# First up unit as a residual term plus a scaled output term, and buffer places that join the slab ring one by one

**Profile.** How to read it: one execution, slowest core, us unless ns; L and a number is a source line. 1 busy time by engine, 2 the same in 40 slices (tenths; PEclk the granted TensorE clock), 3 DMA queues, 4 the chain that set the end, 5 groups by cost and what they waited for, 6 DMA issues and landing times. The chain is left out here.

```text
span 525.8 us, 6938 instructions; the slowest of 8 cores (519.6 to 525.8 us)
## 1 busy us (share of the span) xinstructions
PE 491.1 (93%) x2540; PEld 301.1 (57%) x2540; DVE 277.0 (53%) x495; ACT 219.0 (42%) x374; POOL 84.7 (16%) x57
## 2 busy tenths in 40 slices
PE   4799999999999999999999999989989995999994
PEld 2476556666766587587664656656779632333320
DVE  1674578457865544974548737657731253222212
ACT  3534465324334625753313338675673323322211
POOL 2031111222211131111103212133000000000000
PEclk9899999999999999999999999999999996888887
DMA  8996566764568655545679876956699599999992
GB/s 191 332 334 208 197 241 227 266 251 162 190 198 268 209 193 209 174 139 199 218 232 326 305 249 218 293 204 236 207 315 353 184 328 320 340 341 327 327 345 94
DMA packets 36147, 130.78 MB, mean 249 GB/s; under 512 B 4305, under 2 KB 4561, under 8 KB 35858
## 3 DMA queue, kind: packets, MB, share of 16 engines
q1 hardware_dynamic: 35008, 125.36, 70.8%
q10 hardware_dynamic: 1106, 4.99, 3.1%
HBM read 130.06 MB, written 0.26 MB: 248 GB/s over the span
## 5 line engine op out<-in xcount | busy, mean ns | idle before, releaser
L561 POOL TENSOR_TENSOR w_lo<-raw,w_hi 128x1024 fp32r<-128x1024 f32 x31 | 76.6, 2472 | 276.5 <-ACT w_hi L865 276.5
L598 PE MATMUL bank<-h_hi,w_hi 128*128 128x512 f32 (+1 forms) x264 | 105.2, 399 | 2.4 <-issue 2.4
L598 PE MATMUL bank<-h_lo,w_hi 128*128 128x512 f32 (+1 forms) x264 | 101.4, 384 | 0.0
L598 PE MATMUL bank<-h_hi,w_lo 128*128 128x512 f32 (+1 forms) x264 | 101.3, 384 | 0.0
L938 ACT ACTIVATE btmp<-bank 64x512 f32<-64x512 f32 x51 | 29.8, 592 | 130.6 <-PE bank L668 130.2
L668 PE MATMUL bank<-raw,own_st 128*64 128x512 f32 (+1 forms) x288 | 74.6, 604 | 0.0
L1245 DVE SCALAR_TENSOR_TENSOR cv<-xpad,cols,cv 128x512 f32<-128x512 f32 x72 | 68.1, 945 | 2.6
L598 PEld LDWEIGHTS bank<-h_hi,w_hi 128*128 128x128 f32 x264 | 49.6, 188 | 28.9 <-issue 18.8
L598 PEld LDWEIGHTS bank<-h_hi,w_lo 128*128 128x128 f32 x264 | 49.6, 188 | 10.2
L598 PEld LDWEIGHTS bank<-h_lo,w_hi 128*128 128x128 f32 x264 | 49.7, 188 | 9.3 <-issue 0.5
L1243 DVE TENSOR_SCALAR cv<-xpad,cols 128x512 f32<-128x512 f32 x24 | 15.3, 637 | 69.0 <-ACT xpad L897 63.7
(11 more groups left out here) (261 smaller groups left out, 601.7 us busy)
## 6 DMA issues: line engine op xcount, KB each, us to landing
raw<-in_stream SPq DMA_DIRECT2D x234, 512.0 KB, 7.2
h_tok<-in_x SPq DMA_DIRECT2D x4, 512.0 KB, 10.7
xt<-in_x ACTq DMA_DIRECT2D x4, 512.0 KB, 5.5
memT<-in_memT ACTq DMA_DIRECT2D x1, 1024.0 KB, 10.8
mem<-in_mem ACTq DMA_DIRECT2D x1, 1024.0 KB, 8.3
q_tok<-in_x_own ACTq DMA_DIRECT2D x1, 256.0 KB, 8.5
zg<-in_post ACTq DMA_DIRECT2D x1, 256.0 KB, 9.6
zg<-in_fpost ACTq DMA_DIRECT2D x1, 256.0 KB, 9.7
```

Source lines behind the costliest of these rows:

```text
L561: g.tensor_tensor(w_lo[SLOT[n]][:], raw[SLOT[n]][:], w_hi[ORDER[n] % HI_RING][:].bitcast(F32), ALU.subtract).then_inc(sem("lo_pool"), 1)
L598: last = mm(bank[use % 2][:, c], l[:, w], rr[:, k, c], start=k == 0 and j == 0, stop=k == KT - 1 and j == 2)
```

**Timings so far.**

| what | value |
|---|---|
| time, median of 3 runs | 531.02 us (527.11 to 542.78) |
| the profiled execution's own time | 527.58 us |
| its span, slowest core (core 1) | 525.8 us |
| spans of the 8 cores | 519.6 to 525.8 us |
| TensorE matmul busy | 491.1 us (93%) |
| VectorE, ScalarE, GpSimd busy | 277.0, 219.0, 84.7 us |
| DMA moved | 130.78 MB, mean 249 GB/s |
| mean granted clock, core 1 and core 4 | 0.959 and 0.985 |

**Reference program.**

```python
x = x + rmsnorm(merged @ w_out[l], norm_mix_post[l])
h = rmsnorm(x, norm_ffn_pre[l])
g, u = jnp.split(h @ w_ffn_up[l], 2, axis=-1)
x = x + rmsnorm((jax.nn.silu(g) * u) @ w_ffn_down[l], norm_ffn_post[l])
```

**Change tried.** The first unit of `up` is computed from two terms. The row `x2` is `x + rstd * (out * post)`, so unit 0 becomes `(x * fpre) @ W + rstd * ((out * post * fpre) @ W)`. The first term (`ux`, from the own tokens transposed in `xo`) and the second (`up 0`, from the output row transposed in `os`) use the same four slabs; `ux 0` and `ux 1` take two slabs each, and `upo` the first two slabs of the second term. VectorE then combines them into `a_up[0]`. The other ten units are as before.

The places under `V` and `AT` join the ring at five points instead of one: two after `("X", 0, 7)`, one each after `("X", 1, 1)`, `("X", 1, 3)` and `("X", 1, 5)`, and three after `("X", 1, 7)`. For this `xt`, `ht_hi` and `ht_lo` are laid out by channel tile first and `AT`, `AT_hi`, `AT_lo` by half first. The four loads of `xt`, now in pieces of 512 bytes, are all issued after `("B", "wv", 1)`; before, two of them were issued at `S` 16 and 17.

```diff
-    ("A", "S", 16), ("sT", 4), ("gsig", 4), ("gsig", 5), ("gsig", 2), ("pnorm",), ("xload", 2),
-    ("A", "S", 17), ("sY", 4), ("pT",), ("B", "gate", 3), ("ssmq", 0), ("ssmn", 0), ("xload", 3),
+    ("A", "S", 16), ("sT", 4), ("gsig", 4), ("gsig", 5), ("gsig", 2), ("pnorm",),
+    ("A", "S", 17), ("sY", 4), ("pT",), ("B", "gate", 3), ("ssmq", 0), ("ssmn", 0),
...
-    ("A", "S", 21), ("xload", 0), ("T", "xa", 0), ("sT", 6), ("B", "brxa", 0),
-    ("A", "S", 22), ("xload", 1), ("sY", 6), ...
+    ("A", "S", 21), ("xload", 0), ("xload", 1), ("T", "xa", 0), ("sT", 6), ("B", "brxa", 0),
+    ("A", "S", 22), ("xload", 2), ("xload", 3), ("sY", 6), ...
...
-    ("B", "brhg", 1), ("B", "brhg", 2), ("B", "brhg", 3), ("T", "mg", 0), ("T", "mg", 1),
+    ("B", "brhg", 1), ("B", "brhg", 2), ("B", "brhg", 3), ("T", "xo", 0), ("T", "mg", 0), ("T", "mg", 1),
     ("B", "out", 0), ("B", "out", 1), ("T", "mg", 2), ("T", "mg", 3), ("B", "out", 2), ("B", "out", 3), ("B", "out", 4),
-    ("x2",), ("T", "h2", 0),
+    ("ux", 0), ("T", "os", 0), ("T", "os", 1), ("x2",), ("ux", 1), ("upo",), ("T", "h2", 0), ("uxe",),
...
-         (None, ("X", 1, KT - 1), (("V", 0), ("V", 4), ("V", 8), ("V", 12), ("AT", 0), ("AT", 4), ("AT", 8), ("AT", 12))),
+         (None, ("X", 0, KT - 1), (("AT", 0), ("AT", 8))),
+         (None, ("X", 1, 1), (("V", 0),)),
+         (None, ("X", 1, 3), (("V", 4),)),
+         (None, ("X", 1, 5), (("V", 8),)),
+         (None, ("X", 1, 7), (("V", 12), ("AT", 4), ("AT", 12))),
...
-        xt = Region(V_AT, KI_AT)("xt", [P, TT, D])
+        xt = Region(V_AT, KI_AT)("xt", [P, KT, TT, P])
...
-                            sp.wait_ge(sem("ax"), 2 * KT)
+                            sp.wait_ge(sem("ax"), KT * step[1] + step[2] + 1)
...
+            def up_residual(part):
+                pe.wait_ge(sem("st_xo"), 1)
+                for j in (2 * part, 2 * part + 1):
+                    n = FIRST_SLAB["up", 0] + j
+                    wait_slab(n)
+                    for i in range(2):
+                        last = mm(bank[2 + UNIT["ux", 0] % 2][i * OWN:i * OWN + OWN, :], xo_st[:, 2 * j + i, :],
+                                  raw[SLOT[n]][:, i * 512:i * 512 + 512], start=j == 0, stop=j == 3)
+                last.then_inc(sem("up_x"), 1)
...
+                elif name == "xo":
+                    pe.wait_ge(sem("x_own_in"), 16)
+                    last = transposes(b, x_tok, KT)
+                elif name == "os":
+                    pe.wait_ge(sem("b_evac"), UNIT["out", c] + 1)
+                    last = transposes(b, wo, KT // 2, c * D // 2)
...
-                act.dma_start(xt[:, t, :], x_in[:, t, :]).then_inc(sem(f"xt_in{t}"), 16)
+                act.wait_ge(sem("slab_used"), LAST_SLAB["wv", 1] + 1)
+                act.dma_start(xt[:, :, t, :], x_in[:, t, :].rearrange("p (k c) -> p k c", c=P)).then_inc(sem(f"xt_in{t}"), 16)
...
+                if c == 0:
+                    dve.wait_ge(sem("b_evac"), u + 1)
+                    dve.wait_ge(sem("row_rs"), 1)
+                    STT(a_up[0][:], a_up[0][:], row_rs[:, 0:1], up_x[:], ALU.mult, ALU.add).then_inc(sem("up_0"), 1)
```

More of the change, by code:

```diff
@@ L63 @@
 for _name, _w in (("lb0", KT), ("lb1", KT), ("hg", KT), ("conv", TAPS * CONVT), ("cb", CONVT),
-                  ("ssm", INNER // P), ("mem", KT), ("fpre", KT), ("pre", KT)):
+                  ("ssm", INNER // P), ("mem", KT), ("fpre", KT), ("pre", KT), ("post", KT)):
     COLS[_name] = (_n, _w)
@@ L89 @@
     ("A", "S", 20), ("sY", 5), ("B", "wv", 1), ("T", "ssm", 0),
[1 row of a table removed]
-    ("A", "S", 22), ("xload", 1), ("sY", 6), ("merge", "brxa", 0), ("B", "brxa", 1), ("merge", "brxa", 1), ("B", "brssm", 0), ("merge", "brssm", 0),
[1 row of a table added]
+    ("A", "S", 22), ("xload", 2), ("xload", 3), ("sY", 6), ("merge", "brxa", 0), ("B", "brxa", 1), ("merge", "brxa", 1), ("B", "brssm", 0), ("merge", "brssm", 0),
     ("A", "S", 23), ("csilu", 23), ("B", "brssm", 1), ("merge", "brssm", 1),
@@ L154 @@
             UNIT[_s[1], PARTS[_s[1]][_s[2]][0]] = len(UNIT)
+    elif _s == ("ux", 0):
+        UNIT[_s] = len(UNIT)
     elif _s[0] == "B":
@@ L160 @@
 NSLABS = len(SLABS)
-T_BANK = {"C": 4, "q": 4, "hg": 4, "xq": 7, "xa": 7, "ssm": 7, "h2": 6}
+T_BANK = {"C": 4, "q": 4, "hg": 4, "xq": 7, "xa": 7, "ssm": 7, "h2": 6, "xo": 7}
 def t_bank(name, c):
     if name == "mg":
-        return 4 + c
+        return (4, 5, 6, 4)[c]
+    if name == "os":
+        return (5, 7)[c]
     return 6 + c % 2 if name == "act" else T_BANK[name]
@@ L311, in layer @@
         x_rs = r("x_rs", [P, TT])
-        m_ss = r("m_ss", [P, 2])
-        m_rs = r("m_rs", [P, 2])
+        m_sr = r("m_sr", [P, 4])
+        m_ss, m_rs = m_sr[:, 0:2], m_sr[:, 2:4]
+        post_fpre = lb_tmp
         mx = r("mx", [P, 2])
@@ L337, in layer @@
         h_tok = Region(V_AT, KI_AT)("h_tok", [P, TT, D])
-        xt = Region(V_AT, KI_AT)("xt", [P, TT, D])
-        ht_lo = Region(V_AT, KI_AT)("ht_lo", [P, TT, D], F32R)
+        xt = Region(V_AT, KI_AT)("xt", [P, KT, TT, P])
+        ht_lo = Region(V_AT, KI_AT)("ht_lo", [P, KT, TT, P], F32R)
         r = Region(KI_AT, G_AT)
@@ L346, in layer @@
         sxt = [Region(at, at + 8)(f"sxt{i}", [P, KT, GROUPS // 2, OWN]) for i, at in enumerate((ACTS + 12, KI_AT))]
-        ht_hi = Region(G_AT, G_AT + 16)("ht_hi", [P, TT, D], F32R)
+        ht_hi = Region(G_AT, G_AT + 16)("ht_hi", [P, KT, TT, P], F32R)
         r = Region(G_AT, END)
@@ L358, in layer @@
         AT_AT = (r.at - base) / KB
-        AT = r("AT", [P, TT, GROUPS, OWN])
-        AT_hi = r("AT_hi", [P, TT, GROUPS, OWN], F32R)
-        AT_lo = Region(AT_AT, AT_AT + 8)("AT_lo", [P, TT, GROUPS, OWN], F32R)
+        AT = r("AT", [P, 2, TT, GROUPS // 2, OWN])
+        AT_hi = r("AT_hi", [P, 2, TT, GROUPS // 2, OWN], F32R)
+        AT_lo = Region(AT_AT, AT_AT + 8)("AT_lo", [P, 2, TT, GROUPS // 2, OWN], F32R)
         Y_AT = (r.at - base) / KB
@@ L421, in layer @@
         sm_st = [Region(at, at + 2)(f"sm_st{i}", [P, KT, OWN]) for i, at in enumerate((C_AT, C_AT + 2.125))]
+        xo_st = Region(C_AT + 2.125, C_AT + 4.125)("xo_st", [P, KT, OWN])
+        os_st = Region(AT_AT - 2, AT_AT)("os_st", [P, KT, OWN])
         starts = {"W": W, "V": V_AT, "KI": KI_AT, "ACTS": ACTS, "HI": HI, "AT": AT_AT, "Y": Y_AT}
@@ L435, in layer @@
         wo = r("wo", [OWN, D])
-        xn2 = r("xn2", [OWN, D])
+        xn2 = r("xn2", [OWN, 512])
+        up_x = r("up_x", [OWN, 512])
         a_up = [r(f"a_up{i}", [OWN, 512]) for i in range(2)]
@@ L563, in _ @@
             for i in range(4):
-                h = slice(2 * i, 2 * i + 2)
+                half, h = i // 2, slice(i % 2 * 2, i % 2 * 2 + 2)
                 pool.wait_ge(sem("AT_hi"), i + 1)
-                g.tensor_tensor(AT_lo[:, :, h, :], AT[:, :, h, :], AT_hi[:, :, h, :].bitcast(F32),
+                g.tensor_tensor(AT_lo[:, half, :, h, :], AT[:, half, :, h, :], AT_hi[:, half, :, h, :].bitcast(F32),
                                 ALU.subtract).then_inc(sem("AT_lo"), 1)
@@ L608, in scores_by_tokens @@
                 wait(pe, "a_evac", use - 1)
-                w, hs = slice(k * P, (k + 1) * P), slice(4 * half, 4 * half + 4)
                 for t in range(TT):
                     for j, (l, rr) in enumerate(((ht_hi, AT_hi), (ht_hi, AT_lo), (ht_lo, AT_hi))):
-                        last = mm(bank[use % 2][:, 0:4 * OWN], l[:, t, w], rr[:, t, hs, :].rearrange("p h t -> p (h t)"),
+                        last = mm(bank[use % 2][:, 0:4 * OWN], l[:, k, t, :], rr[:, half, t].rearrange("p h t -> p (h t)"),
                                   start=t == 0 and j == 0, stop=t == TT - 1 and j == 2)
@@ L644, in products @@
                              i, j == 0, j == 3) for i in range(2)]
+                if (kind, c) == ("up", 0):
+                    return [(UNIT["up", 0], os_st[:, 2 * j + i, :], ("st_os", j // 2 + 1), i * 512, 512, 0,
+                             i, j == 0, j == 3) for i in range(2)]
                 name, ns, k0, ready = ST_OF[kind], slabs_of(kind, c), 2 * j, 1
@@ L654, in own_tokens @@
                     return
+                if (kind, c) == ("up", 0) and slabs is None:
+                    slabs = (2, 3)
                 for j in slabs or range(slabs_of(kind, c)):
@@ L836, in qk_transposes, with up_residual_unit @@
                 transposes(6, qk_tok[h % 2], KT).then_inc(sem("small"), 1)
-            do = {"A": all_tokens, "B": own_tokens, "T": token_to_channel, "norm": norm_transposes, "dt": dt_product, "dtT": dt_transposes,
+            def up_residual_unit(part):
+                if part == 0:
+                    wait(pe, "b_evac", UNIT["ux", 0] - 1)
+                up_residual(part)
+            do = {"ux": up_residual_unit, "upo": lambda: own_tokens("up", 0, (0, 1)),
+                  "A": all_tokens, "B": own_tokens, "T": token_to_channel, "norm": norm_transposes, "dt": dt_product, "dtT": dt_transposes,
```

(63 more changed lines are left out.)

**Predicted.** The prediction took TensorE (core 1, clock 0.81) and the weight stream (core 4) to bound the end side by side. The residual term's 3 to 4 us and the hole's 5.5 us became 4.5 us off: 526.0 us, range 520.0 to 531.0.

**Effect.** The kernel now needs 1.1% less time.

| | before | after |
|---|---|---|
| median time, 20 runs each | 530.86 us | 522.94 us |
| lowest time | 525.89 us | 520.90 us |
| ratio, 95% interval | | 0.9893 [0.9864, 0.9921] |
| profiled execution, its own time | 527.58 us | 527.42 us |
| its spans, cores 0 to 7 | 520.6 525.8 520.0 522.8 525.3 520.3 522.7 519.6 | 516.4 518.8 525.7 525.4 516.4 519.3 518.2 520.2 |

The ratio compares fast executions alone, those in which no die was slowed by more than 1% by a low clock, while the medians in the table take in all twenty. So the change is 1.07% faster (0.79 to 1.36%), about 5.6 us. The profiled execution after hides it: cores 2 and 3 have clock 0.81 from some point between 370 and 380 us to the end, and they alone end at 525 us; the other six end at 516.4 to 520.2 us. So core 1 is read here for what the change does, and core 2 for what a low clock does to it.

What follows compares the result with a forecast made beforehand.

Steps and rivals of the forecast that it cites:

- the residual term: First up unit in two terms, core 1: TensorE gains net about 2 us, 3 to 4 us with vanished slab waits.
- Two limits side by side: Last 100 us: core 1 at clock 0.81 keeps TensorE busy, core 4 waits for bytes; both end within 0.5 us.
- The hole: Weight stream before the last scores-by-tokens step ends: 5.5 us lost on core 1; closing it ends byte-bound cores that much earlier.
- The sum: Whole kernel, set by the slowest core: 3 to 5.5 us off, taken as 4.5 us, giving 526.0 us from 531.02.
- The way to the other side: Mid-kernel: four token loads in one block hold up the stream and the limiter starts earlier, giving 534 us.

**Why the prediction was right.**

The main cause first. The change is 5.6 us faster mainly because it closes a hole in the weight stream; 4.7 us come by that alone. Before, eight buffer places joined the ring together when the last scores-by-tokens step was over, and in the 18 us around that moment the eight cores moved 238 GB/s where they can move 335, a loss of 5.2 us. In the change it no longer stops, with the DMA share near 1.00 from there until the last slab lands, and on cores at full clock the last slab sets the end. With the places joining one by one and the residual term left out, the kernel ran at ratio 0.9911 [0.9883, 0.9940]; with the residual term and the places still joining together, at 0.9992 [0.9977, 1.0007]; with the first `up` unit as before and the places joining even later, so that 1.9 us more of stream were lost, at 1.0034, 1.8 us slower.

Point by point:

- **Two limits side by side.** The forecast read one core at clock 0.81 as bound by TensorE and another at 1.00 as bound by bytes. Both readings hold, though on the first core too the last wait was for a slab, landed at 511.2 us, with 7.6 us of matmuls behind it. In the profile after, the six cores at full clock wait for slabs and end by 520.2 us, and the two at 0.81 have TensorE busy 52.00 of 52 us from 453 to 505 us and end at 525.4 and 525.7. The kernel with the places joining one by one and no residual term shows it best: against the kernel before on the same chip, cores with a mean clock above 0.975 ended 5.9 us earlier (median 522.7 to 516.8 us), those near 0.96 only 2.7 us earlier (522.8 to 520.1). But the two are not equally common: in eleven of the twenty executions of the change all eight cores had a clock of 0.989 or more, so the case bound by bytes is the usual one, and the sum needed its term and hardly the other.
- **The hole, put at 5.5 us.** Right in mechanism and size: 5.2 us lost on the mean of eight cores, 4.7 us of time gained by closing it alone, and 5.9 us on the cores at full clock.
- **The residual term, put at a net of about 2 us of TensorE's time plus 1 to 2 us of vanished waits.** This is the step that failed, in two ways. As a term of the sum, "net about 2 us" was too small: from the end of `out` to the end of the third `up` unit TensorE took 15.6 us with the term and 19.2 to 20.3 us without it at otherwise full clock, 3.6 to 4.7 us. The forecast charged the 16 extra records at the rate of clock 0.81 and the 16 extra transposes at 2.2 us; they ran at clock 1.00, 16 records in 3.8 us, eight transposes in 0.88 us, and the eight of the own tokens fell into a wait for the merge that was there anyway. And "3 to 4 us on core 1" does not reach the end where the stream sets it: added to the kernel before by itself, the term changed the time by 0.08%, inside its interval. It only lengthened TensorE's waits for slabs, which the forecast had vanish: by its weight loads on core 1, 28.1 us in the change against 13.8 us without the term, and 8.2 us before at clock 0.81. With only half of each slab of `down` loaded, 5.77 MB less, one execution each, it was worth 3.2 us.
- **What the forecast did not have:** the low clock near the end, which its TensorE-bound core took as given, goes with TensorE's rest before `x2`. A core's mean clock lay between 0.955 and 0.972 in 28 of 168 cases before and in 14 of 48 with the places joining one by one and the rest kept; without the rest it never did, in 88 cases with the term alone and 160 of the change. Where the hole was closed and the rest kept, such a core ended last in five of six executions, at 521.86 to 523.63 us, and the sixth took 520.33 us. So once the stream is whole the term may be worth up to some 1.7 us through the clock; that rests on one execution.
- **The sum, 4.5 us.** 5.6 us measured (4.2 to 7.2 by the interval), and the median of 522.94 us lies in the range, 3.1 us under the 526.0 of the forecast. (531.02 less 4.5 is 526.5, and 531.02 was the median of three executions, one of them at 542.78.) It had the right size since the hole alone carries it, not since the two terms both came true on their cores; that the mean of the two came near is luck.
- **The way to the other side**, token loads in one block that hold up the stream and a limiter that starts earlier. The first did not come, and the second is not shown. The four loads took 8.1 us to land in the median instead of 5.5, and 16.7 us at most, but they were issued by 271.3 us and first read at 315.0 us, and no instruction waited for them. An earlier low clock did come in the profile after, on cores 2 and 3 between 370 and 380 us, and nine of the twenty executions of the change had cores at 0.945 or less. But that start lies 60 us ahead of the rest that was filled, and the kernel before had cores at 0.938 or less in six of seven executions on another chip, so nothing lays it to the change; eleven of twenty stayed at 0.989 or more on all cores.

The view that shows the loads is the tile view of `xt`, core 1, after:

```profile
L957 ACTq DMA_DIRECT2D xt<-in_x x4: 418/506/592, 258.3 to 271.3; - x4
L952 ACT ACTIVATE ht_hi<-xt,x_rs x4: 1134/1136/1152, 315.0 to 365.9; 128x1024 fp32r<-128x1024 f32 x4
...
DMA to landing us min/median/max: 7.2/8.1/16.7
```

On the rate itself: the Trainium skill, "HBM Reference", section "Specifications (TRN2)", gives an effective 358 GB/s for each core when both cores of a memory domain stream. This case's traces, with all eight cores streaming, show 330 to 338 GB/s by core from 430 to 500 us, before and after, at DMA share 0.99 to 1.01, a little below it.

What stays open: whether the residual term adds about 1 us, the difference of the two ratios, to the closed hole at the full stream. The change and the kernel without the term but with the places joining one by one have 0.9893 and 0.9911 with intervals that overlap, and they did not run side by side.

**What to carry to other kernels.**

Where one stream of weights is saturated to the end, look for the last stretch in which it stood still, and count the places that could have been free by then: a microsecond of hole there was about a microsecond of time here, and splitting one release into several closed it, with no cost that the time shows. Filling TensorE's idle time behind that point was worth nothing while the hole was open (-0.4 us, inside the interval), even though the chain of waits passes through that idle time, and 3.2 us once the stream was shorter. Read the limit on more than the slowest core, for a slow clock on two cores can make the profile of a faster kernel show the old span.

**What the runs showed of the hardware.**

- Clock 0.81 came by pairs of cores. In the profile before, cores 0 to 3, 6 and 7 have it from 453 us on, and cores 4 and 5 on the same die as 6 and 7 keep 1.00 to the end. Windows of cores 5 and 6, before:

```profile
453.00:470.00 17.00, 17.00 (x82) 5.58 (x80) 5.62 (x14) 3.97 (x8) 0.00 (x0) 1.00 0.98 315
```

```profile
453.00:470.00 17.00, 17.00 (x68) 5.20 (x66) 5.11 (x12) 3.43 (x8) 0.00 (x0) 0.81 1.01 333
```

  82 records against 68 in the same 17 us is close to the ratio of the clocks. In the change's profile it was cores 2 and 3, from between 370 and 380 us. The Trainium skill, "TensorE: Matmul & The Clock Gate", section "Seeing it yourself", names this state, 13/16 of 2.4 GHz, as a current limit that takes a whole die; the value agrees, the extent here was a pair of cores.
- The low clock near the end goes with TensorE's rest. In three profiled kernels in which TensorE rests 5 us before `x2` and resumes at clock 0.50, the 0.81 began shortly after on six, two and two cores; in a fourth, four cores rested at clock 1.00 and stayed there. With the rest filled it began there on none. Over all executions on one chip, a core had a mean clock of 0.955 to 0.972 in 58 of 296 cases with the rest (three kernels) and in 0 of 88 without it. That kernel without it differs from the kernel before in the residual term, the layouts and the token loads. The kernel with the places joining one by one and no term, 14 of 48, differs from the change in the term alone, and the change has 0 of 160 in executions not beside it. So the term takes the low clock away here; whether it is the rest, the restart at 0.50 or the different work behind it that brings it is not told apart.
- A rest of 5 us cost more than itself: clock 0.50 lay over part of the next 6 us, and the first three `up` units (48 records) took 12.2 to 13.8 us against 10.6 at full rate (32 records in 7.09 us). The upper values are in part from cores that went to 0.81 meanwhile.
